# Attention of a hybrid layer: where the probabilities are normalised, how the maximum is negated, and when the sink's exponential is taken

## The chip, the cores and the metric

The kernel runs on one core of one Trainium2 chip. The metric is the device time of one execution in microseconds (us), lower is better. Three runs of the kernel before gave 2323.5, 2317.22 and 2328.41 us, median 2323.5 us.

## The reference, cut to what matters

The program is a two-layer encoder over 1024 frames of 1024 channels. Layer 0 has two head groups, sliding-window attention with sinks (8 query heads, 2 key heads, width 64) and a gated DeltaNet; layer 1 is a recurrent block; each is followed by a top-2 mixture of 32 experts. The change touches the attention alone, which computes:

```python
s = jnp.einsum('bnqkgd,bnjkd->bnkgqj', qc, kb) * (hd ** -0.5)
s = jnp.where(valid[None, :, None, None, None, :], s, -jnp.inf)
sink = sinks.astype(F32).reshape(kv, g)[None, None, :, :, None, None]
m = jnp.maximum(s.max(-1, keepdims=True), sink)
p = jnp.exp(s - m)
denom = p.sum(-1, keepdims=True) + jnp.exp(sink - m)
o = jnp.einsum('bnkgqj,bnjkd->bnqkgd', p / denom, vb)
```

Each chunk of 64 queries sees its own chunk of keys and the one before it: 128 keys.

## The kernel before, in words

`program` runs stages one after the other, each a block in which every engine has its own instruction list and which ends with a wait for all engines. The stage here is `attention` (line 559), called by `hybrid` between `delta_keys` (the keys of the DeltaNet) and `delta_net`. It treats 8 tiles of 128 queries (t = 0 to 7), all 8 heads in a tile, so a tile's scores are 128 partitions by 1024 values. Its lists are:

- TensorE, in each round t: the scores of tile t into two PSUM banks (`scores`, lines 609 and 613, which wait for the exponentials of tile t-2), the product with the values of tile t-2 (`values`, L636), the transposes of the probabilities of tile t-1 (`turn_p`, L621, which wait for the semaphore `normed`). The scores of tile t+1 therefore stand behind the transposes of tile t-1.
- VectorE, in each round t: `maxima(t)` (a reduction of the scores, L661, and three operations on 128x8: L662 scales and takes the maximum with the sink, L663 forms sink minus maximum, L664 negates the maximum), `normalise(t-1)` (L669 adds the sink's exponential to the sum, L670 the reciprocal, L671 multiplies the 128x1024 probabilities by it), and a share of another computation, `inverse.run(t)`: five steps of an elimination (two dependent `tensor_tensor` each, L900 and L902, both inputs of both in SBUF) that inverts 32x32 systems for the DeltaNet. All 31 steps are spread over rounds 0 to 6 (five a round, the last in round 6).
- ScalarE, in each round t: `exps(t)` (the exponential of the sink's gap, L688, then one exponential with a running sum for each head, L691), a copy of the finished output of tile t-2 (L705) and of the transposed probabilities of tile t-1 (L700). After the exponentials of tile 7 it also transposes the inverses (`inverse.turn`, L910).
- SyncE: loads for the elimination at the start, then it waits for the elimination's end, stores its result (L883), waits for ScalarE's transposed copy and for both stores, and issues the 16 loads of joins (L936) that the next stage begins with.
- GpSimd: one memset (L594).

`Steps.link` (L98) is a helper: it has VectorE wait for its own last operation by a semaphore. Three rotating slots hold the scores and the small values `mx` (slot row 0: maximum, 1: sink term, 2: sums, 3: reciprocal).

Of the kernel before, what the change touches and what calls it, by code (L numbers as in the profile page):

```python
# [15 lines left out]
ACT = mybir.ActivationFunctionType  # L16
# [5 lines left out]
P = 128  # L22
SEQ = 1024
D = 1024
NT = SEQ // P
# [3 lines left out]
A_HEADS, A_KV, A_HD = 8, 2, 64  # L29
# [529 lines left out]
def attention(m, qT, kT, v_tok, inverse, joins):  # L559
# [7 lines left out]
    with scope:  # L567
# [5 lines left out]
            ("scored", "masked", "maxed", "expsink", "exp", "normed"))  # L573
        turned, p_out, mixed, y_done = (sem(f"att_{x}") for x in ("p_turned", "p_out", "pv_done", "y_done"))
        s_dve, s_v, before = sem("att_dve"), sem("att_v_back"), sem("att_v_zero")
        raw = lambda t: ps[:, 2 * (t % 2):2 * (t % 2) + 2, :].rearrange("p b (h w) -> p (b h) w", w=P)

        with nc.Block() as block:
            @block.sync
            def _(sp):  # L580
                sp.dma_start(v_back[C:, :, :], v_tok[0:C, :, :]).then_inc(s_v, 16)
                sp.dma_start(v_back[0:C, 1:, :], v_tok[C:, 0:NT - 1, :]).then_inc(s_v, 16)
                inverse.load(sp)
                sp.wait_ge(joins.zero, 3)
                for t in range(2):
                    joins.load_near(sp, t)
                inverse.store(sp)
                sp.wait_ge(inverse.stored, 32)
                for t in range(2):
                    joins.load_blocks(sp, t)  # L590

            @block.gpsimd
            def _(pool):
                pool.memset(v_back[0:C, 0, :], 0.0).then_inc(before, 1)  # L594

            @block.tensor
            def _(pe):
                def scores(t):
                    if t >= 2:
                        pe.wait_ge(expd, t - 1)  # L600
                    for i in range(4):
                        for g in range(A_KV):
                            b = 64 * g
                            for half in range(2):
                                q = slice(t * P + C * half, t * P + C * (half + 1))
                                out = ps[C * half:C * (half + 1), 2 * (t % 2) + g, i * P:(i + 1) * P]
                                if t == 0 and half == 0:
                                    for part in range(2):
                                        pe.matmul(out[:, C * part:C * (part + 1)], qT[b:b + 64, i, q], kT[b:b + 64, 0:C],
                                                  start=True, stop=True)  # L610
                                else:
                                    first = t * P - C + C * half
                                    mm = pe.matmul(out, qT[b:b + 64, i, q], kT[b:b + 64, first:first + P], start=True, stop=True)
                    mm.then_inc(scored, 1)

                def turn_p(t):
                    pe.wait_ge(normed, t + 1)
                    if t:
                        pe.wait_ge(p_out, t)
                    for hd in range(A_HEADS):  # L620
                        mm = pe.transpose(ps[:, 4 + hd // 4, (hd % 4) * P:(hd % 4 + 1) * P], s[:, t % 3, hd, :], m.c(C_ID))  # L621
                    mm.then_inc(turned, 1)

                def values(t):
                    pe.wait_ge(p_out, t + 1)
                    if t == 0:
                        pe.wait_ge(s_v, 32)
                        pe.wait_ge(before, 1)
                    if t >= 2:
                        pe.wait_ge(y_done, t - 1)  # L630
                    out = ps[:, 6 + t % 2, :].rearrange("p (c w) -> p c w", w=P)
                    for g in range(A_KV):
                        for half, v in enumerate((v_back, v_tok)):
                            for odd in range(2):
                                q = slice(C * half, C * (half + 1))
                                mm = pe.matmul(out[C * odd:C * (odd + 1), 2 * g:2 * g + 2, q], v[:, t, 64 * g:64 * g + 64],  # L636
                                               pT[:, t % 2, 4 * g + odd:4 * g + 4:2, q], start=True, stop=True)
                    mm.then_inc(mixed, 1)

                for t in range(NT + 2):  # L640
                    if t < NT:
                        scores(t)
                    if t >= 2:
                        values(t - 2)
                    if 1 <= t <= NT:
                        turn_p(t - 1)

            @block.vector
            def _(v):
                steps = Steps(v, s_dve)  # L650
                sink = m.rows[:, R_SINK:R_SINK + 8]

                def maxima(t):
                    mt = mx[:, t % 3]
                    v.wait_ge(scored, t + 1)
                    if t == 0:
                        mask = m.cst[:, None, C_AMASK:C_AMASK + P].to_broadcast([P, A_HEADS, P])
                        steps.link(v.tensor_tensor(s[:, 0], raw(0), mask, ALU.add))
                        steps.link(v.tensor_reduce(mt[:, 0, :], s[:, 0], AX, ALU.max))
                    else:  # L660
                        steps.link(v.tensor_reduce(mt[:, 0, :], raw(t), AX, ALU.max))  # L661
                    steps.link(v.scalar_tensor_tensor(mt[:, 0, :], mt[:, 0, :], A_HD ** -0.5, sink, ALU.mult, ALU.max))  # L662
                    steps.link(v.tensor_tensor(mt[:, 1, :], sink, mt[:, 0, :], ALU.subtract))  # L663
                    v.tensor_scalar(mt[:, 0, :], mt[:, 0, :], -1.0, None, ALU.mult).then_inc(maxed, 1)  # L664

                def normalise(t):
                    mt = mx[:, t % 3]
                    v.wait_ge(expd, t + 1)
                    steps.link(v.tensor_tensor(mt[:, 2, :], mt[:, 2, :], mt[:, 1, :], ALU.add))  # L669
                    steps.link(v.reciprocal(mt[:, 3, :], mt[:, 2, :]))  # L670
                    v.tensor_tensor(s[:, t % 3], s[:, t % 3], mt[:, 3, :, None].to_broadcast([P, A_HEADS, P]), ALU.mult  # L671
                                    ).then_inc(normed, 1)

                for t in range(NT + 1):
                    if t < NT:
                        maxima(t)
                    if t:
                        normalise(t - 1)
                    inverse.run(v, steps, t)

            @block.scalar
            def _(act):
                def exps(t):
                    act.wait_ge(maxed, t + 1)
                    if t >= 3:
                        act.wait_ge(turned, t - 2)
                    mt = mx[:, t % 3]
                    act.activation(mt[:, 1, :], mt[:, 1, :], ACT.Exp).then_inc(expsink, 1)  # L688
                    for hd in range(A_HEADS):
                        src = raw(t)[:, hd] if t else s[:, 0, hd]  # L690
                        ins = act.activation(s[:, t % 3, hd], src, ACT.Exp, scale=A_HD ** -0.5,  # L691
                                             bias=mt[:, 0, hd:hd + 1], accum_out=mt[:, 2, hd:hd + 1])
                    act.wait_ge(expsink, t + 1)
                    ins.then_inc(expd, 1)

                def copy_p(t):
                    act.wait_ge(turned, t + 1)
                    if t >= 2:
                        act.wait_ge(mixed, t - 1)
                    act.activation(pT[:, t % 2].rearrange("p h w -> p (h w)"), ps[:, 4:6, :].rearrange("p b f -> p (b f)"),  # L700
                                   ACT.Copy).then_inc(p_out, 1)

                def copy_y(t):
                    act.wait_ge(mixed, t + 1)
                    act.activation(hT[:, 0:4, t * P:(t + 1) * P], ps[:, 6 + t % 2, :].rearrange("p (c w) -> p c w", w=P),  # L705
                                   ACT.Copy).then_inc(y_done, 1)

                for t in range(NT + 2):
                    if t < NT:
                        exps(t)  # L710
                    if t == NT - 1:
                        inverse.turn(act)
                    if t >= 2:
                        copy_y(t - 2)
                    if 1 <= t <= NT:
                        copy_p(t - 1)
# [1787 lines left out]
```

## Time and profile before

| what | value |
|---|---|
| median of three runs | 2323.5 us |
| the profiled execution's own time | 2325.35 us |
| its span from first to last instruction | 2323.5 us |
| TensorE busy in the span | 2148.4 us (92%) |
| VectorE busy | 1753.4 us (75%) |
| ScalarE busy | 1412.1 us (61%) |
| GpSimd busy | 497.4 us (21%) |
| mean granted TensorE clock | 0.951 |

Busy time is the time in which an engine had an instruction running. The attention stage lies between 328 and 402 us, 3% of the span; the expert stages take most of the rest. A row of the timeline gives start, duration, engine, line, operation, output and input with their sizes, a count, and in square brackets the idle time before it with the instruction that ended it.

### The profile page before, as it was taken

How to read it: one execution, taken by the hardware profiler on the slowest of the kernel's cores; microseconds unless marked ns; L12 is line 12 of the kernel's file. 1: busy time of each engine (PE TensorE's matmuls, PEld its weight loads, DVE VectorE, ACT ScalarE, POOL GpSimd, SP SyncE). 2: the span in 40 equal slices, each digit the busy share in tenths (PEclk: the TensorE clock that was granted, in tenths of full speed). 3: DMA queues.
4: the chain of work that ended last, by engine and by line, in shares of the span. 5: the costliest groups of instructions: out<-in, count | busy, mean ns of one | idle time of the engine just before them, and what ended most of it. 6: DMA issues, size and time to landing. Idle time of an engine off the chain costs nothing. (4 is left out here: it accounts for less than half of the span.)

```text
span 2323.5 us, 29920 instructions
## 1 busy us (share of the span) xinstructions
PE 2148.4 (92%) x10657; PEld 1748.6 (75%) x10657; DVE 1753.4 (75%) x1800; ACT 1412.1 (61%) x1511; POOL 497.4 (21%) x317
## 2 busy tenths in 40 slices
PE   8999866989989999999997899989899999999995
PEld 7777655868768888888884677768678888888872
DVE  5378866563689988999884785563789899899877
ACT  3344455253168788788874438753268878887862
POOL 0000030001124333333320001111213333333322
PEclk9999976999889999999998899999799999999997
DMA  4121011141079999999974231051189999999956
GB/s 155 46 73 37 27 30 50 28 184 46 28 288 392 377 384 392 393 387 395 387 296 174 83 118 29 26 233 42 63 322 392 382 387 393 382 399 388 389 223 238
DMA packets 133598, 526.10 MB, mean 226 GB/s; under 512 B 36592, under 2 KB 41104, under 8 KB 99728
## 3 DMA queue, kind: packets, MB, share of 16 engines
q1 hardware_dynamic: 114512, 491.46, 55.8%
q0 software_dynamic: 19008, 33.60, 3.8%
q8 instruction: 50, 0.82, 0.1%
q14 instruction: 28, 0.23, 0.0%
HBM read 505.32 MB, written 51.92 MB: 240 GB/s over the span
## 5 line engine op out<-in xcount | busy, mean ns | idle before, releaser
L2235 DVE TENSOR_TENSOR w_lo_e<-raw,w_hi_e 128x2048 fp32r<-128x2048 f32 x192 | 438.9, 2292 | 52.5 <-ACT w_hi_e L2184 47.7
L2184 ACT ACTIVATE w_hi_e<-raw 128x2048 fp32r<-128x2048 f32 x192 | 367.7, 1918 | 127.1 <-PE ps L1455 103.0
L1453 PE MATMUL ps<-w_hi_e,x_hi_e 128*128 128x512 f32 x1024 | 407.9, 398 | 16.8 <-DVE x_lo_e L2240 13.5
L1455 PE MATMUL ps<-w_hi_e,x_lo_e 128*128 128x512 f32 x1024 | 401.1, 392 | 0.0
L1454 PE MATMUL ps<-w_lo_e,x_hi_e 128*128 128x512 f32 x1024 | 400.6, 391 | 0.0
L2235 DVE TENSOR_TENSOR w_lo_e<-raw_more_e,w_hi_e 128x2048 fp32r<-128x2048 f32 x128 | 292.8, 2288 | 53.2 <-ACT w_hi_e L2184 49.9
L2184 ACT ACTIVATE w_hi_e<-raw_more_e 128x2048 fp32r<-128x2048 f32 x128 | 245.7, 1919 | 21.5 <-PE ps L1455 14.3
L2092 POOL DMA_INDIRECT expert_rows<-hT,idx_e x64 | 96.3, 1504 | 673.2 <-ACT hT L2198 673.2
L1453 PEld LDWEIGHTS ps<-w_hi_e,x_hi_e 128*128 128x128 f32 x1024 | 193.8, 189 | 56.2 <-DVE x_lo_e L2240 13.9
L1455 PEld LDWEIGHTS ps<-w_hi_e,x_lo_e 128*128 128x128 f32 x1024 | 193.4, 189 | 41.7
L1454 PEld LDWEIGHTS ps<-w_lo_e,x_hi_e 128*128 128x128 f32 x1024 | 194.0, 189 | 38.2
L1453 PE MATMUL ps<-w_hi_e,hid_hi_e 128*128 128x512 f32 x512 | 199.4, 389 | 3.4 <-ACT hT L2198 3.4
L1454 PE MATMUL ps<-w_lo_e,hid_hi_e 128*128 128x512 f32 x512 | 199.2, 389 | 0.0
L1455 PE MATMUL ps<-w_hi_e,hid_lo_e 128*128 128x512 f32 x512 | 199.2, 389 | 0.0
L2184 ACT ACTIVATE w_hi_e<-hT 128x2048 fp32r<-128x2048 f32 x64 | 123.2, 1926 | 48.0 <-PE ps L1455 48.0
L2235 DVE TENSOR_TENSOR w_lo_e<-hT,w_hi_e 128x2048 fp32r<-128x2048 f32 x64 | 146.3, 2286 | 0.0
L1581 POOL TENSOR_TENSOR h<-h,ln_o 128x1024 f32<-128x1024 f32 x16 | 38.2, 2389 | 406.9 <-DVE h L1733 406.9
L2076 POOL COPY idx_e<-src_idx 128x1 int32 (+1 forms) x64 | 113.2, 1768 | 3.7 <-DMA hT<-h_rows,src_idx 3.6
L1453 PEld LDWEIGHTS ps<-w_hi_e,hid_hi_e 128*128 128x128 f32 x512 | 96.1, 188 | 23.7 <-issue 3.8
L1455 PEld LDWEIGHTS ps<-w_hi_e,hid_lo_e 128*128 128x128 f32 x512 | 96.1, 188 | 20.0
L1454 PEld LDWEIGHTS ps<-w_lo_e,hid_hi_e 128*128 128x128 f32 x512 | 96.1, 188 | 19.8
L2088 POOL COPY idx_e<-dst_idx 128x1 int32 (+1 forms) x64 | 109.2, 1706 | 0.0
(439 smaller groups left out, 4361.9 us busy)
## 6 DMA issues: line engine op xcount, KB each, us to landing
raw<-in_moe_w_up SPq DMA_DIRECT2D x126, 1024.0 KB, 8.0
raw_more_e<-in_moe_w_down SPq DMA_DIRECT2D x64, 1024.0 KB, 7.7
raw_more_e<-in_moe_w_gate SPq DMA_DIRECT2D x62, 1024.0 KB, 7.1
hT<-in_moe_w_gate SPq DMA_DIRECT2D x62, 1024.0 KB, 7.0
raw<-in_moe_w_down SPq DMA_DIRECT2D x62, 1024.0 KB, 8.9
y_c<-expert_rows SPq DMA_DIRECT2D x32, 512.0 KB, 10.5
h_rows<-h SPq DMA_DIRECT2D x24, 512.0 KB, 2.7
w_ch<-in_w_ch SPq DMA_DIRECT2D x17, 512.0 KB, 3.6
```

The source lines that it names most:

```text
L1453: pe.matmul(out, lhs[0], rhs[0], start=start, stop=False)
L1454: pe.matmul(out, lhs[0], rhs[1], start=False, stop=False)
L1455: return pe.matmul(out, lhs[1], rhs[0], start=False, stop=stop)
L1581: pool.tensor_tensor(h[:, t, :], h[:, t, :], ln[:, 1, :], ALU.add).then_inc(ready, 1)
L2076: pool.tensor_copy(at, m.src_idx[:, bass.ds(b, 1)]).then_inc(idx_src, 1)
L2088: pool.tensor_copy(idx[:, j, 1:2], m.dst_idx[:, bass.ds(b, 1)]).then_inc(idx_dst, 1)
L2092: pool.indirect_dma_start(m.y_dram, bass.IndirectOffsetOnAxis(ap=idx[:, j, 1:2], axis=0), y[:, j, :], None, bounds_check=last_row, oob_is_ ...
L2184: act.activation(w_hi[:, p.split, :], ring[p.raw], ACT.Copy).then_inc(taken, 1)
L2235: v.tensor_tensor(w_lo[:, p.split, :], ring[p.raw], w_hi[:, p.split, :].bitcast(F32), ALU.subtract).then_inc(split, 1)
```

## The change

The multiplication by the reciprocal leaves VectorE (one 128x1024 `tensor_tensor`) and becomes eight `tensor_scalar` of 128x128 on GpSimd, one for each head. The negative maximum is formed in one operation from the negated sink, which is made once in row 4 of slot 0. The sink's term is formed on GpSimd, as sink plus negative maximum, and its exponential is taken behind the heads' exponentials; the semaphore `expd` now comes from it.

```diff
             @block.gpsimd
             def _(pool):
                 pool.memset(v_back[0:C, 0, :], 0.0).then_inc(before, 1)
+                def sinks(t):
+                    mt = mx[:, t % 3]
+                    pool.wait_ge(maxed, t + 1)
+                    pool.tensor_tensor(mt[:, 1, :], sink, mt[:, 0, :], ALU.add).then_inc(sunk, 1)
+                def normalise(t):
+                    mt = mx[:, t % 3]
+                    pool.wait_ge(shared, t + 1)
+                    for hd in range(A_HEADS):
+                        ins = pool.tensor_scalar(s[:, t % 3, hd], s[:, t % 3, hd], mt[:, 3, hd:hd + 1], None, ALU.mult)
+                    ins.then_inc(normed, 1)
+                for t in range(NT + 1):
+                    if t < NT:
+                        sinks(t)
+                    if t:
+                        normalise(t - 1)
...
             @block.vector
-                sink = m.rows[:, R_SINK:R_SINK + 8]
+                steps.link(v.tensor_scalar(below, sink, -1.0, None, ALU.mult))
...
-                    steps.link(v.scalar_tensor_tensor(mt[:, 0, :], mt[:, 0, :], A_HD ** -0.5, sink, ALU.mult, ALU.max))
-                    steps.link(v.tensor_tensor(mt[:, 1, :], sink, mt[:, 0, :], ALU.subtract))
-                    v.tensor_scalar(mt[:, 0, :], mt[:, 0, :], -1.0, None, ALU.mult).then_inc(maxed, 1)
-                def normalise(t):
+                    v.scalar_tensor_tensor(mt[:, 0, :], mt[:, 0, :], -A_HD ** -0.5, below, ALU.mult, ALU.min
+                                           ).then_inc(maxed, 1)
+                def shares(t):
                     mt = mx[:, t % 3]
                     v.wait_ge(expd, t + 1)
                     steps.link(v.tensor_tensor(mt[:, 2, :], mt[:, 2, :], mt[:, 1, :], ALU.add))
-                    steps.link(v.reciprocal(mt[:, 3, :], mt[:, 2, :]))
-                    v.tensor_tensor(s[:, t % 3], s[:, t % 3], mt[:, 3, :, None].to_broadcast([P, A_HEADS, P]), ALU.mult
-                                    ).then_inc(normed, 1)
+                    v.reciprocal(mt[:, 3, :], mt[:, 2, :]).then_inc(shared, 1)
...
             @block.scalar
-                    act.activation(mt[:, 1, :], mt[:, 1, :], ACT.Exp).then_inc(expsink, 1)
                     for hd in range(A_HEADS):
                         src = raw(t)[:, hd] if t else s[:, 0, hd]
-                        ins = act.activation(s[:, t % 3, hd], src, ACT.Exp, scale=A_HD ** -0.5,
-                                             bias=mt[:, 0, hd:hd + 1], accum_out=mt[:, 2, hd:hd + 1])
-                    act.wait_ge(expsink, t + 1)
-                    ins.then_inc(expd, 1)
+                        act.activation(s[:, t % 3, hd], src, ACT.Exp, scale=A_HD ** -0.5,
+                                       bias=mt[:, 0, hd:hd + 1], accum_out=mt[:, 2, hd:hd + 1]).then_inc(expsink, 1)
+                    act.wait_ge(sunk, t + 1)
+                    act.wait_ge(expsink, A_HEADS * (t + 1))
+                    act.activation(mt[:, 1, :], mt[:, 1, :], ACT.Exp).then_inc(expd, 1)
```

## Rows read from the trace of the kernel before

**Rows 1.** Busy time by engine in a stretch: bounds, length, busy (count), clock, DMA.
```profile
328.00:402.00 74.00, 40.83 (x480) 33.65 (x482) 49.78 (x124) 38.05 (x153) 0.20 (x1) 0.64 0.12 34
```

**Rows 2.** Waits between 326 and 404 us: who waited, for whom, total, times, longest.
```profile
PE ps L621 <- DVE scores L671: 25.4, 7, 10.4
...
DVE mx L661 <- PE ps L613: 4.5, 3, 3.1
```

**Rows 3.** Timeline of VectorE: round 1 of the stage, start of rounds 2 and 7.
```profile
338.95 1.23 DVE L661 TENSOR_REDUCE mx<-ps 128x8 f32<-128x1024 f32 x1
340.21 0.17 DVE L662 SCALAR_TENSOR_TENSOR mx<-mx,rows 128x8 f32<-128x8 f32 x1
...
340.62 0.17 DVE L664 TENSOR_SCALAR mx<-mx 128x8 f32<-128x8 f32 x1
340.70 0.16 DVE L669 TENSOR_TENSOR mx<-mx 128x8 f32<-128x8 f32 x1
340.89 0.20 DVE L670 RECIPROCAL mx<-mx 128x8 f32<-128x8 f32 x1
341.13 1.22 DVE L671 TENSOR_TENSOR scores<-scores,mx 128x1024 f32<-128x1024 f32 x1
342.27 0.31 DVE L900 TENSOR_TENSOR iv_part<-iv_a,iv_t 128x156 f32<-128x156 f32 x1
...
346.43 1.22 DVE L661 TENSOR_REDUCE mx<-ps 128x8 f32<-128x1024 f32 x1 [0.29 <-PE ps L613]
...
383.71 1.23 DVE L661 TENSOR_REDUCE mx<-ps 128x8 f32<-128x1024 f32 x1 [3.08 <-PE ps L613]
```

**Rows 4.** Timeline of TensorE: transposes and scores at either clock, the last transposes.
```profile
342.41 1.97 PE L621 MATMUL ps<-cst,scores 128*128 128x128 f32 x8 [10.36 <-DVE scores L671]
...
365.51 1.09 PE L621 MATMUL ps<-cst,scores 128*128 128x128 f32 x8 [2.06 <-DVE scores L671]
366.54 1.10 PE L613 MATMUL ps<-kT,qT 64*64 64x128 f32 x32
...
393.79 1.97 PE L621 MATMUL ps<-cst,scores 128*128 128x128 f32 x8
```

**Rows 5.** Timeline of ScalarE: the end of the stage.
```profile
388.43 2.00 ACT L910 ACTIVATE iv_a<-iv_t 128x1024 f32<-128x1024 f32 x1
...
398.89 0.60 ACT L705 ACTIVATE hT<-ps 128x512 f32<-128x512 f32 x1 [2.07 <-PE ps L636]
```

**Rows 6.** Timeline of SyncE's queue: the last issues of the stage.
```profile
393.08 7.45 SPq L936 DMA_DIRECT2D joins<-inverses  x16
```

**Rows 7.** The elimination's first line: durations in ns, minimum, median, maximum.
```profile
L900 DVE TENSOR_TENSOR iv_part<-iv_a,iv_t x31: 182/358/425, 336.1 to 380.2; 128x31 f32<-128x31 f32 x2, 128x60 f32<-128x60 f32 x2, 128x87 f32<-128x87 f32 x2, 128x112 f32<-128x112 f32 x2
```

**Rows 8.** GpSimd's instructions by form in the whole span: busy us, mean ns.
```profile
L2314 POOL TENSOR_TENSOR h<-h,ln_c 128x1024 f32<-128x1024 f32 x7 | 16.5, 2359 | 35.4 <-DVE h L2383 35.4
...
L815 POOL TENSOR_TENSOR dk_decay<-dk_decay,cst 128x512 f32<-128x512 f32 x8 | 10.2, 1273 | 9.3 <-ACT dk_decay L805 8.5 <-PE ps L770 0.9
...
L886 POOL MEMSET iv_t<- 128x1024 f32 x1 | 0.9, 947 | 0.0
...
L888 POOL MEMSET iv_t<- 128x32 f32 x1 | 0.2, 155 | 0.1
```

**Rows 9.** Timeline of GpSimd: copies of 128x1 in the expert stages.
```profile
787.05 1.83 POOL L2088 COPY idx_e<-dst_idx 128x1 int32 x1
...
1727.22 1.36 POOL L2076 COPY idx_e<-src_idx 128x1 int32<-128x1 int32 x1
...
2257.94 0.19 POOL L2088 COPY idx_e<-dst_idx 128x1 int32 x1
```

**Rows 10.** Timeline of VectorE at the first two of these copies.
```profile
786.55 2.29 DVE L2235 TENSOR_TENSOR w_lo_e<-raw_more_e,w_hi_e 128x2048 fp32r<-128x2048 f32 x1 [0.80 <-ACT w_hi_e L2184]
...
1726.24 6.69 DVE L2235 TENSOR_TENSOR w_lo_e<-raw,w_hi_e 128x2048 fp32r<-128x2048 f32 x3
```

More of the change, by code:

```diff
@@ L575, in attention @@
         s_dve, s_v, before = sem("att_dve"), sem("att_v_back"), sem("att_v_zero")
+        sunk, shared, s_pool = sem("att_sunk"), sem("att_shared"), sem("att_pool")
+        sink, below = m.rows[:, R_SINK:R_SINK + 8], mx[:, 0, 4, :]
         raw = lambda t: ps[:, 2 * (t % 2):2 * (t % 2) + 2, :].rearrange("p b (h w) -> p (b h) w", w=P)
@@ L677, in _ @@
                     if t:
-                        normalise(t - 1)
+                        shares(t - 1)
                     inverse.run(v, steps, t)
```

## The prediction

> **What bounds the kernel now.** First the busy time by stretch for the stage that the diff touches: 74.0 us, 3% of the span, in which no engine is full; VectorE leads with 49.8 us and the granted TensorE clock is 0.64 [rows 1]. So it is a chain through several engines, and the busy shares can't tell what an edit is worth. The waits name its links: TensorE's transposes wait 25.4 us for VectorE's multiplication L671, and VectorE's reduction waits for the scores only 4.5 us, three times [rows 2]. Then VectorE's timeline, round by round. I write T for the start of the reduction L661 in a round. In round 1, T is 338.95, the multiplication starts at T + 2.18 and ends at T + 3.40, the elimination starts at T + 3.32, and the next reduction starts at T + 7.48, after 0.29 us of waiting for scores [rows 3]. TensorE's transposes start 0.06 us after the multiplication [rows 3, 4]; with the scores behind them the next reduction could start 4.0 us later at the low clock (342.41 to 346.43), and about 2.1 us later at the high one (365.51 to 366.54 + 1.10) [rows 3, 4]. So two loops of nearly one length run through a round: VectorE's own (3.3 us of softmax plus ten elimination operations) and one of VectorE's first part, multiplication, transposes, scores. From the reduction of round 1 to that of round 7 six rounds take 383.71 - 338.95 = 44.76 us, 7.46 each [rows 3]. The second loop had 3.46 us up to the transposes, so at 7.46 it would close with 4.0 us for TensorE.
>
> What ends the stage is the other chain: ScalarE's copy L910 starts at 388.43, which is T + 4.72 in round 7; SyncE stores it and issues 16 loads from 393.08 to 400.53; ScalarE's last copy is done at 399.49, a microsecond before [rows 3, 5, 6]. So the end is T of round 7 plus a constant, and the whole question is how long the six rounds before it become. The next stage starts behind a wait for all engines; nothing in it can take the difference back.
>
> **The change, part by part.**
>
> *The small operations.* L663 and L664 go: 0.4 us between L662 and the point where L669 starts [rows 3]. Behind an operation that nothing waits for, the next starts 0.08 us before its end (340.62 + 0.17 to 340.70) [rows 3]. So the new round is: reduction to T + 1.26, L662's successor, L669 at T + 1.35, reciprocal at T + 1.54, done at T + 1.74; the elimination starts at T + 1.66 instead of T + 3.32. VectorE's own loop loses 1.66 us and is at most 1.66 + 10 x 0.47 = 6.4 us (0.425 for the longest operation and 0.045 between two) [rows 3, 7]. That loop no longer decides unless something holds it up. The one added negation of the sink runs before the first scores are there; nothing waits for it. Round 1 starts where it did, because the elimination's start in round 0 follows the landing of its input, not the softmax.
>
> *The scalings.* Eight `tensor_scalar` of 128x128 on GpSimd replace one operation of 1.22 us. The trace has no such form there. By its rows a two-input `tensor_tensor` costs (2359 - 1273)/512 = 2.12 ns an element and 0.19 us besides, so 0.46 us for 128 elements; that is the upper end. A memset, with no input, costs (947 - 155)/992 = 0.80 ns an element and 0.13 besides, so 0.23 us: the lower end [rows 8]. A scaling reads one tensor and one column; I take 0.30, nearer the memset. If nothing disturbs them the multiplication of a tile is done at T + 1.8 + 8 x 0.30 = T + 4.2 against T + 3.40: later, on the loop that now decides.
>
> *What disturbs them.* GpSimd's copy of a 128x1 column takes 0.19 us when VectorE is idle [rows 9]. In the expert stages the same copy takes 1.83 us at 787.05: it ends at 788.88, and VectorE's `tensor_tensor` with two inputs in SBUF ends at 788.84 [rows 9, 10]. I went through 120 copies in these stages: 114 of them end within 0.03 us of the point 0.05 us after such an operation. The copy of 1.36 us ends at 1728.58, 0.05 after the first of three that run back to back, so GpSimd gets its turn between two of them [rows 9, 10]. The elimination is made of exactly such operations, in a row, and it starts at T + 1.66, before GpSimd can. So scalings and elimination take turns: I expect each scaling to wait for one elimination operation.
>
> The Trainium skill ("SBUF — State Buffer", section "Who interferes with whom") says that a VectorE instruction with two SBUF inputs and a GpSimd instruction that reads SBUF exclude each other for the whole instruction, whichever came first. The rows agree for the case in which VectorE came first, with the 0.04 us above; no row shows a VectorE instruction held by GpSimd. By the rule VectorE waits too and the sum is the one of the forecast; if only GpSimd can be held, the last rival but one is nearer.
>
> *The sum of a round.* The first scaling starts when the first elimination operation is done. Each turn is 0.36 us of elimination (the median of L900) [rows 7] and the scaling's hold. Its cost besides the elements can pass under VectorE's operation, but no row shows that; I take the whole 0.30. Multiplication done at T + 1.66 + 8 x (0.36 + 0.30) + 0.05 = T + 7.0. Then 0.06 and TensorE. Of TensorE I take 3.7 us: the six intervals of before average 3.5 (20.9 in all; the ends are 4.0 and 2.1 [rows 3, 4]), and longer idle times before them should show the low clock more often. A round is 10.8 us, five rounds 53.8. Round 6 has only two elimination operations left, of 0.2 us: 1.66 + 0.4 + 8 x 0.30 + 0.1 + 3.7 = 8.3. Together 62.1 us against 44.76: +17.3 us. VectorE's own loop would be 6.4 + 8 x 0.30 = 8.8 us at most, below 10.8: it is not what decides. With 0.16 us a scaling (0.80 ns an element and 0.06) the sum is 6.7 us less, with 0.46 it is 7.7 us more.
>
> The skill ("GPSIMD Engine Reference", section "Engine selection") calls one-input operations roughly line-rate there and two-input ones twice as slow; that speaks for the memset's 0.23 us [rows 8], and by it the sum would be 17.3 - 48 x 0.07 = +14.0 us.
>
> *The exponentials.* The heads' exponentials start about 0.5 us sooner (0.4 for L663 and L664, 0.1 for the sink's that stood before them), and the sink's comes behind them with a wait for their end: ScalarE's copy L910 starts some 0.15 us sooner in round 7. GpSimd's `sinks(t)` stands before the scalings of tile t-1 in its list; it needs only L662's result at T + 1.43, and is over before the reciprocal. Behind `normalise` on VectorE and on GpSimd nothing else of this stage waits.
>
> *The tail.* The scalings of tile 7 meet no elimination. They are done at about T + 4.7 + 0.4 + 8 x 0.30 = T + 7.6; TensorE needs them at 393.79, T + 10.08 [rows 3, 4]: hidden up to 0.6 us a scaling. No DMA is issued differently.
>
> Total: 2325.35 (the profiled execution's own time) + 17.3 - 0.15 = 2342.5 us. That execution lies 1.85 above the median of the three runs, so 2341 on the runs' scale.
>
> **The rivals.**
>
> - *No interference* (chance 0.18). For it: each scaling is short and the copies that were held read another tile in another stage. Against it: 114 of 120. Six rounds of 1.8 + 2.4 + 0.06 + 3.5 = 7.76 us are 46.6, +1.8 us; with 0.23 us a scaling it is 43.2, 1.5 us faster than before. This is the case that is not slower: it decides if a scaling costs under 0.26 us with the elimination beside it. At 0.46 us it is +9.5. About 2325.
> - *GpSimd keeps the port for all eight* (0.13). Its queue is always full, so VectorE may wait for the whole row of eight. Multiplication done at T + 4.5, a round of 8.0 us by TensorE, and VectorE's loop becomes 1.66 + 4.5 + 2.4 = 8.6 in the long rounds. Together about 49.3, +4.5 us: 2328. No row speaks for or against it, except that GpSimd was the one that waited in every case.
> - *VectorE always wins* (0.13): the scalings start when the ten operations are over. Six rounds of 1.66 + 0.1 + 2.4 + 0.06 + 3.7 = 7.9 plus 52 operations x 0.40 = 21: 68.5, +23.5 us, 2347. Against it the copy that got in between at 1728.58; for it, that VectorE's gaps in the elimination are only 0.045 us.
> - *Taking turns*, the forecast: 0.56.
>
> **How the numbers follow.** A measurement of this kernel tells about 0.5% (11.6 us) from no change. Above that lie the forecast, if a scaling holds over 0.18 us (0.47 of its 0.56), all of "VectorE always wins" (0.13) and a little of the others (0.02): slower 0.62. Faster by more than that would need 11.6 us out of 44.76: 0.02. Same: 0.36. The range runs from 2327, between the first two rivals, to 2353, the last rival with scalings of 0.43 us; some 0.13 is left below and 0.05 above. The forecast's own range is 2334 to 2349.
>
> **What would show it.** Right: reductions L661 some 10 to 11 us apart in rounds 1 to 5 and about 8 in round 6; elimination operations alternating with scalings, with pauses of 0.2 to 0.4 us between them; TensorE's transposes waiting for GpSimd; the stage near 91 us. Wrong: elimination operations 0.4 us apart while scalings run (no interference), or a single pause of 2 us (GpSimd keeps the port), or scalings only behind the tenth (VectorE wins). Scalings far from 0.3 us move the result by 8 x 6 times the difference. If TensorE shows the high clock throughout, 1.5 us a round come off.

## The result, and the profile after

| | before | after |
|---|---|---|
| median of four runs each | 2321.99 us | 2346.4 us (2344.64 to 2349.31) |
| ratio, 95% interval | | 1.011 (1.0091 to 1.0129) |
| profiled execution, its span | 2325.35, 2323.5 us | 2345.37, 2343.6 us |
| six rounds, reduction of round 1 to that of round 7 | 44.76 us | 64.31 us |

The change makes the kernel 1.1% slower; 2341 was forecast. The rounds got 19.6 us longer where 17.3 were forecast, and the profiled executions differ by 20.0 us. The medians differ by 24.4 us (21.1 to 30.0 by the interval), where 17.5 were forecast; what lies beyond the rounds' 19.6 was not traced to a place. The sum came near, but not by all of the steps that were put down for it.

The waits of the changed stage, 326 to 425 us (who waited, for whom, total, times, longest). The transposes now wait for GpSimd, and the reduction, which had waited three times, waits in each of the rounds 2 to 7 [rows 2]:

```profile
PE ps L641 <- POOL scores L607: 46.7, 7, 14.3
...
DVE mx L681 <- PE ps L633: 30.5, 6, 8.4
```

VectorE's timeline: the reductions of rounds 1, 2, 3 and 7, parts of rounds 1, 2 and 4, and the next stage's first operation. In round 2 the loop that VectorE alone closes is over at 357.87, 3.6 us before the scores are there. The operations of the elimination take 0.55 us in the middle of the round, with 0.03 us between them, and so does a smaller one in round 4 (0.53 us):

```profile
339.67 1.23 DVE L681 TENSOR_REDUCE mx<-ps 128x8 f32<-128x1024 f32 x1
...
341.33 0.27 DVE L917 TENSOR_TENSOR iv_part<-iv_a,iv_t 128x156 f32<-128x156 f32 x1
...
350.83 1.23 DVE L681 TENSOR_REDUCE mx<-ps 128x8 f32<-128x1024 f32 x1 [5.24 <-PE ps L633]
...
352.49 0.35 DVE L917 TENSOR_TENSOR iv_part<-iv_a,iv_t 128x231 f32<-128x231 f32 x1
...
354.52 0.56 DVE L917 TENSOR_TENSOR iv_part<-iv_a,iv_t 128x247 f32<-128x247 f32 x1
355.11 0.55 DVE L919 TENSOR_TENSOR iv_t<-iv_t,iv_part 128x247 f32<-128x247 f32 x1
...
357.45 0.42 DVE L919 TENSOR_TENSOR iv_t<-iv_t,iv_part 128x255 f32<-128x255 f32 x1
361.45 1.23 DVE L681 TENSOR_REDUCE mx<-ps 128x8 f32<-128x1024 f32 x1 [3.58 <-PE ps L633]
...
378.06 0.53 DVE L917 TENSOR_TENSOR iv_part<-iv_a,iv_t 128x175 f32<-128x175 f32 x1
...
403.98 1.22 DVE L681 TENSOR_REDUCE mx<-ps 128x8 f32<-128x1024 f32 x1 [8.35 <-PE ps L633]
...
421.05 0.06 DVE L1119 MEMSET dn_eps<- 128x1 f32 x1 [11.96 <-PEq L580]
```

The same two operations of the elimination before, with the 0.42 and 0.34 us that are their own, and the next stage's first operation:

```profile
351.49 0.42 DVE L900 TENSOR_TENSOR iv_part<-iv_a,iv_t 128x247 f32<-128x247 f32 x1
...
368.69 0.34 DVE L900 TENSOR_TENSOR iv_part<-iv_a,iv_t 128x175 f32<-128x175 f32 x1
...
401.00 0.06 DVE L1102 MEMSET dn_eps<- 128x1 f32 x1 [10.72 <-PEq L578]
```

GpSimd's timeline in rounds 1, 2, 6 and 7 (start, duration of the whole group, count). Eight scalings take 5.24, 4.70 and 4.72 us; in round 7, where tile 6 and tile 7 follow each other without any elimination, sixteen take 9.33, so 0.583 us each:

```profile
341.51 5.24 POOL L607 TENSOR_SCALAR scores<-scores,mx 128x128 f32<-128x128 f32 x8
...
352.67 4.70 POOL L607 TENSOR_SCALAR scores<-scores,mx 128x128 f32<-128x128 f32 x8
...
395.44 4.72 POOL L607 TENSOR_SCALAR scores<-scores,mx 128x128 f32<-128x128 f32 x8
...
405.82 9.33 POOL L607 TENSOR_SCALAR scores<-scores,mx 128x128 f32<-128x128 f32 x16
```

TensorE's transposes in rounds 1 and 6 and the last ones. Those of rounds 1 to 7 all take 1.97 us, at a granted clock of 0.50 (1.2 of 2.4 GHz); before, one group took 1.09 us at a clock of 1.00 [rows 4] and three took 1.34 to 1.59 us at 0.64 to 0.76:

```profile
346.81 1.97 PE L641 MATMUL ps<-cst,scores 128*128 128x128 f32 x8 [14.33 <-POOL scores L607]
...
400.22 1.97 PE L641 MATMUL ps<-cst,scores 128*128 128x128 f32 x8 [5.74 <-POOL scores L607]
...
415.54 1.89 PE L641 MATMUL ps<-cst,scores 128*128 128x128 f32 x8
```

The end of the stage, SyncE's queue and then ScalarE. It answers to [rows 5, 6]:

```profile
413.13 7.44 SPq L953 DMA_DIRECT2D joins<-inverses  x16
```

```profile
408.55 1.93 ACT L927 ACTIVATE iv_a<-iv_t 128x1024 f32<-128x1024 f32 x1
...
419.68 0.60 ACT L722 ACTIVATE hT<-ps 128x512 f32<-128x512 f32 x1 [1.19 <-PE ps L656]
```

### The profile page after: what moved, and what is told of

It reads as the page before. It is cut to its first block and busy times, and to the rows that moved or that the text cites. A ratio compares the mean times of both kernels' runs of the same rounds, so it can differ in the third digit from the quotient of the medians.

```text
span 2343.6 us, 29972 instructions
## 1 busy us (share of the span) xinstructions
PE 2149.3 (92%) x10657; PEld 1751.2 (75%) x10657; DVE 1745.0 (74%) x1777; ACT 1413.2 (60%) x1511; POOL 537.2 (23%) x389
## 5 line engine op out<-in xcount | busy, mean ns | idle before, releaser
L2201 ACT ACTIVATE w_hi_e<-raw_more_e 128x2048 fp32r<-128x2048 f32 x128 | 245.7, 1919 | 19.4 <-PE ps L1472 14.3
```

Source lines behind the costliest of these rows:

```text
L2201: act.activation(w_hi[:, p.split, :], ring[p.raw], ACT.Copy).then_inc(taken, 1)
```

## The experiments

"Six rounds" below is always the distance of the reductions of rounds 1 and 7 in one profiled execution. For a measure of its scatter both kernels were profiled a second time. "TensorE's part" of a round is the time from the start of the transposes to the next reduction.

### Both kernels again

> The kernel before again, for a second look at its stage: where a stage's own scatter is. If the six rounds differ by under 0.5 us from the 44.8 of the first look, the 4.5 us that the kernel of the small operations alone showed less are its own, and were given back elsewhere; if they differ by 1 to 3 us (the transposes at the other clock in some rounds), part of it was the scatter of the clock.

> The changed kernel again, as a measure beside the others: 20 to 27 us above the kernel before, six rounds of 63.5 to 65 us, since the transposes and scores should show the low clock in every round again.

Six rounds: 44.28 us before (44.76 in the first profile), 63.64 after (64.31). Medians on this chip: before 2319.96 (17 runs), before again 2322.03 (ratio 1.0005, 0.999 to 1.002), after again 2341.78 (6 runs; ratio 1.0095, 1.0078 to 1.0112). These two kernels repeat their six rounds within 0.5 and 0.7 us; the single `tensor_tensor` below differs by 2.0 between its two profiles. The changed kernel's transposes took 1.97 us in every round again, but the scores behind them took 1.65 to 1.79 us in three rounds and not 1.98, so the clock was low in part of them only. The two profiled executions differ by only 14.7 us here, while the rounds differ by 19.4: the rest of the kernel scatters by about 5 us.

### Without the elimination

```diff
-        for j in range(5 * t, min(5 * t + 5, SUB - 1)):
-            self.eliminate(v, steps, j)
+        if 5 * t <= SUB - 2 < 5 * t + 5:
+            self.eliminate(v, steps, SUB - 2)
```

> This leaves the elimination's steps out except the last one (the inverses are then not computed), so that VectorE has no operation with two SBUF inputs beside the scalings. Own cost (a scaling takes 0.59 us by itself, my theory after the trace of the change): scalings start 0.59 us apart, the rounds 1 to 6 take 62 to 65 us between the reductions of round 1 and of round 7, as in the change (64.3). Taking turns (the forecast: each scaling waits for an elimination operation): scalings 0.30 us apart, the six rounds about 47 us.

The six rounds take 61.82 us, and the whole was 15.2 us above before (2333.26 and 2318.11, one run each). GpSimd's timeline, rounds 1 and 2:

```profile
338.41 4.68 POOL L607 TENSOR_SCALAR scores<-scores,mx 128x128 f32<-128x128 f32 x8
348.83 4.67 POOL L607 TENSOR_SCALAR scores<-scores,mx 128x128 f32<-128x128 f32 x8
```

0.584 us a scaling with nothing beside it, against 4.70 for the eight in round 2 of the change. So the loss is the scalings' own cost. Of the 2.5 us that the elimination adds to the six rounds, 1.0 lies before the transposes (40.4 us in all against 39.5) and 1.5 in TensorE's part (23.9 against 22.3); the second profile of the change has 40.4 and 23.3, so 0.6 of the 1.5 can be scatter.

### A constant instead of the column, and half the width

```diff
-  ins = pool.tensor_scalar(s[:, t % 3, hd], s[:, t % 3, hd], mt[:, 3, hd:hd + 1], None, ALU.mult)
+  ins = pool.tensor_scalar(s[:, t % 3, hd], s[:, t % 3, hd], 0.5, None, ALU.mult)
...
+  ins = pool.tensor_scalar(s[:, t % 3, hd, 0:C], s[:, t % 3, hd, 0:C], mt[:, 3, hd:hd + 1], None, ALU.mult)
```

> The eight scalings multiply by the constant 0.5 instead of by each row's own reciprocal (the probabilities are then not normalised). Cost of the column operand (a scaling must first fetch a column of 128 values from SBUF): scalings 0.3 us apart instead of 0.59, the six rounds about 50 us. Cost of any tensor_scalar on GpSimd: still 0.55 to 0.6 us apart, the six rounds 63 to 65 us.

> The eight scalings treat the first 64 of the 128 columns of each head (the other half stays unnormalised). A cost by the instruction: 0.50 to 0.54 us apart (0.8 to 1.5 ns an element), the six rounds 60 to 62 us. A cost by the element: 0.30 to 0.35 us apart, the six rounds about 52 us.

GpSimd's timeline in round 7, sixteen scalings without an elimination, first with the constant, then with half the width:

```profile
397.42 7.96 POOL L607 TENSOR_SCALAR scores<-scores 128x128 f32<-128x128 f32 x16
```

```profile
396.07 6.70 POOL L607 TENSOR_SCALAR scores<-scores,mx 128x64 f32<-128x64 f32 x16
```

0.498 and 0.419 us each, against 0.583. The column costs 0.085; the other 64 elements cost 0.164, so 2.57 ns an element, 0.33 us for 128; what is left is 0.17. Neither expectation held: it is not mainly the column, nor mainly a price of the instruction, but more than half is the elements. The six rounds fell to 59.9 and 56.1 us. The whole times (2338.36 and 2368.01, one run each) can't be compared: probabilities that are not normalised can change the routing, and with half the width the expert stages treat 66 blocks and not 64.

### Eight tensor_tensor, and a single one

```diff
-  ins = pool.tensor_scalar(s[:, t % 3, hd], s[:, t % 3, hd], mt[:, 3, hd:hd + 1], None, ALU.mult)
+  ins = pool.tensor_tensor(s[:, t % 3, hd], s[:, t % 3, hd], mt[:, 3, hd:hd + 1].to_broadcast([P, P]), ALU.mult)
```

> The change with eight tensor_tensor of 128x128 on GpSimd, the reciprocal's column repeated as their second input, in place of eight tensor_scalar. If the count of instructions is the price: 0.55 to 0.6 us apart as before, the six rounds 63 to 65 us. If the kind of instruction is: about 0.4 us apart (0.19 and 128 times 1.67 ns, from the single one's 1.90 us), the six rounds 54 to 57 us and the whole 8 to 10 us below the change.

GpSimd's timeline in rounds 3 and 7 (here the sixteen show as two groups, the first of them stands):

```profile
359.72 4.21 POOL L607 TENSOR_TENSOR scores<-scores,mx 128x128 f32<-128x128 f32 x8
...
397.24 2.90 POOL L607 TENSOR_TENSOR scores<-scores,mx 128x128 f32<-128x128 f32 x8
```

The kind of instruction is the price: 0.363 us each alone, and the six rounds fall to 57.1 us. The whole, 2335.08 in one run, is 6.7 us below the change where 8 to 10 were expected. And here the elimination does hold GpSimd: 4.21 us beside the elimination's longest operations, 0.526 each, in step with VectorE, whose operations start 0.53 to 0.54 us apart in that round. This is the cost by taking turns that was forecast for the scalings.

```diff
-  for hd in range(A_HEADS):
-      ins = pool.tensor_scalar(s[:, t % 3, hd], s[:, t % 3, hd], mt[:, 3, hd:hd + 1], None, ALU.mult)
-  ins.then_inc(normed, 1)
+  pool.tensor_tensor(s[:, t % 3], s[:, t % 3], mt[:, 3, :, None].to_broadcast([P, A_HEADS, P]), ALU.mult
+                     ).then_inc(normed, 1)
```

> One tensor_tensor of 128x1024 on GpSimd in place of the eight scalings. Own cost of eight short instructions: the single one takes 2.4 us as elsewhere in this kernel, the six rounds take about 6 x (4.3 + 0.06 + 3.6) = 48 us, and the whole is 14 to 17 us below the change. If the elimination's operations and a GpSimd instruction exclude each other for the whole instruction, one elimination operation of each round shows about 2.4 us more than its 0.3 to 0.42. If the elimination disturbs GpSimd instead: the tensor_tensor takes over 4 us and the six rounds over 55 us.

> The kernel of the one tensor_tensor on GpSimd again, timed in rounds. It showed six rounds of 43.4 us, 1.3 less than the kernel before (44.8). If these rounds are all that differs, the whole is 0 to 3 us below the kernel before; if something outside the stage differs, it is above.

The six rounds take 43.42 us in the first profile and 45.40 in the second, where 48 were expected: 2.4 us were taken for the instruction, and it takes 1.90 to 1.97. The 2.0 us between the two profiles lie in TensorE's part (20.7 and 22.6 us); the transposes of round 6 take 1.09 us in the first and 1.97 in the second. The first one's whole time was 2320.47 (one run), the second's median 2323.97 (12 runs; ratio to before 1.0013, 1.0000 to 1.0026), where 0 to 3 us less than before were expected: a miss by a few us, and nearly all of the change's loss gone. VectorE's timeline in round 2 of the first profile, then GpSimd's:

```profile
347.94 0.35 DVE L916 TENSOR_TENSOR iv_part<-iv_a,iv_t 128x231 f32<-128x231 f32 x1
348.33 1.98 DVE L918 TENSOR_TENSOR iv_t<-iv_t,iv_part 128x231 f32<-128x231 f32 x1
350.34 0.41 DVE L916 TENSOR_TENSOR iv_part<-iv_a,iv_t 128x240 f32<-128x240 f32 x1
```

```profile
348.11 1.94 POOL L606 TENSOR_TENSOR scores<-scores,mx 128x1024 f32<-128x1024 f32 x1
```

One operation of the elimination takes 1.98 us in place of 0.40. GpSimd's began at 348.11, while the one before it ran, and ended at 350.05; VectorE's own 0.4 us ended at 350.31. No row of before showed VectorE held; here it is, until GpSimd's instruction is over. The Trainium skill's rule ("SBUF — State Buffer", section "Who interferes with whom") says this exclusion works both ways, and the row agrees.

### The small operations alone, and the scalings alone

The first is the change with this undone, and GpSimd's `normalise` gone with it:

```diff
-                    v.reciprocal(mt[:, 3, :], mt[:, 2, :]).then_inc(shared, 1)
+                    steps.link(v.reciprocal(mt[:, 3, :], mt[:, 2, :]))
+                    v.tensor_tensor(s[:, t % 3], s[:, t % 3], mt[:, 3, :, None].to_broadcast([P, A_HEADS, P]), ALU.mult
+                                    ).then_inc(normed, 1)
```

> The change without its scalings: the multiplication is again one operation on VectorE, while the one-operation maximum, GpSimd's sink term and the sink's exponential behind the heads stay. My theory (all of the loss is the scalings): each round loses the 0.4 us of two small operations, the six rounds take 42 to 43 us (44.8 before, 64.3 with the change) and the whole is 1 to 3 us below the kernel before. Rival (moving the sink's exponential and term costs something): the six rounds are over 45 us and the whole is above the kernel before.

Six rounds of 40.29 us, 4 less than before in either profile, where 42 to 43 were expected. Of this, 2.4 us lie before the transposes (18.3 us against 20.7, 0.4 a round, as expected). The rest lies in TensorE's part (22.0 against 24.1 and 23.6), which moved by 2.0 between two profiles of one kernel above, so it can be the clock's scatter. The whole stayed where it was (2320.61, 12 runs, against 2320.59; ratio 0.9999, 0.9986 to 1.0013), where 1 to 3 us less were expected. The second is the kernel before with the opposite edit (reciprocal to `shared`, the eight scalings on GpSimd):

> The scalings alone, on the kernel before: maximum, sink term and sink's exponential stay as they were. My theory: the scalings' chain starts 0.4 us later in each round than in the change, the six rounds take 66 to 67 us (64.3 with the change, 44.8 before), the whole is 1 to 4 us above the change, 24 to 29 above the kernel before. Rival (the sink's exponential behind the heads is part of the loss): the whole is below the change.

66.81 us; median 2348.74 (4 runs; ratio 1.0114, 1.0091 to 1.0136), 7.0 above the change on the same chip where 1 to 4 were expected. The rounds, 66 to 67 us as expected, give 2.5 to 3.2 of it; where the rest comes from is not shown, and the intervals of the two ratios overlap. So the scalings alone make the whole loss, and the small operations take a little of it back.

### The shares ahead of the maxima

```diff
                 for t in range(NT + 1):
-                    if t < NT:
-                        maxima(t)
                     if t:
                         shares(t - 1)
+                    if t < NT:
+                        maxima(t)
                     inverse.run(v, steps, t)
```

This was done to the kernel of the small operations, and to that of the single `tensor_tensor` (there GpSimd's list has `normalise` ahead of `sinks` as well).

> As the small operations alone, with sum, reciprocal and multiplication of tile t-1 ahead of the maxima of tile t on VectorE, so that the transposes are off the deciding loop. VectorE's own loop decides: rounds of 3 us and the elimination, at least 6.4 us for the exponentials; the six rounds about 41.4 us, the whole 3 us below the kernel before.

> One tensor_tensor on GpSimd, with sum and reciprocal of tile t-1 ahead of the maxima of tile t. GpSimd then works beside the reduction, which reads PSUM, and not beside the elimination. If a GpSimd instruction holds up only VectorE operations with two inputs in SBUF: the reduction stays at 1.23 us, at most 0.7 us of the 1.9 us falls on an elimination operation, and rounds take about 6.2 us, the six 37 to 39 us, the whole 5 to 8 us below the kernel before. If it holds up any VectorE operation: the reduction shows 1.9 to 3 us and the six rounds about 42 us or more.

Six rounds of 41.26 and of 37.71 us, the second the shortest of all; 41.4 and 37 to 39 were expected. Medians 2323.85 (ratio 1.0012, 0.9996 to 1.0029) and 2321.78 (1.0009, 0.9992 to 1.0027), 12 runs each: neither is told from before, where 3 and 5 to 8 us less were expected. VectorE in a round of the second:

```profile
347.02 1.17 DVE L680 TENSOR_REDUCE mx<-ps 128x8 f32<-128x1024 f32 x1
348.23 0.87 DVE L681 SCALAR_TENSOR_TENSOR mx<-mx 128x8 f32<-128x8 f32 x1
349.03 0.39 DVE L916 TENSOR_TENSOR iv_part<-iv_a,iv_t 128x231 f32<-128x231 f32 x1
```

The reduction, whose input is in PSUM, runs at full pace beside GpSimd's 1.90 us (347.19 to 349.09), and the operation on 8 values behind it, with two inputs in SBUF, takes 0.87 us in place of 0.17: it is over when GpSimd is.

No version here beats the kernel before by more than the measurement can tell. In the profiles, stages that the edits don't touch scatter by more than was to be gained: from the memset that begins the routing of layer 0 to the one that begins its combination it took 746.5 and 749.3 us in the two profiles of before, 747.6 with the small operations alone, 742.5 with the shares first. Yet the three intervals reach down to 3.2, 0.9 and 1.9 us below before only, and from the reduction of round 0 to the next stage's first operation the profiled executions are 4.3, 1.7 and 5.9 us shorter or more (64.5, 67.1 and 62.8 us against 69.4 and 68.8; with the shares first, round 0 itself is 1.4 us longer). Either these profiled stages are shorter than usual, or something is given back outside them. Which of the two it is stays open.

## Why the prediction was right, and where not

**What decides.** Right. The stage ends a constant after the reduction of round 7: the next stage's first operation on VectorE is at 401.00 - 383.71 = 17.29 us behind it before, and at 421.05 - 403.98 = 17.07 after; 0.15 less was forecast, it is 0.22 (in the second profiles it is 17.30 and 17.58, so this constant holds to about half a microsecond). The 19.1 us by which the stage grew (89.7 against 70.6, from its first operation on scores to the next stage's first) are nearly the whole difference between the two profiled executions.

**Small operations.** Right as a step: the elimination starts at T + 1.66 (341.33 - 339.67), as worked out. Alone they bring the transposes 0.4 us nearer to the reduction in each round, 2.4 us in all.

**The price of a scaling.** Wrong, and outside its bounds. 0.30 was taken between 0.23 and 0.46; it is 0.583. The step that failed took a two-input `tensor_tensor` as the upper end for an operation with one tensor input. On GpSimd the two forms cost differently: 2.57 ns an element and 0.25 us for the one, 1.72 ns and 0.14 for the other (1.90 us for 1024 and 0.363 for 128 elements, with the column repeated). The Trainium skill's line that one-input operations run near line-rate on GpSimd ("GPSIMD Engine Reference", "Engine selection") would have taken the sum still lower; 0.583 us for 128 elements contradicts it here.

**Each scaling waits for an elimination operation.** Wrong as a cost: the step that failed is that GpSimd pays for the turns. The turns themselves are there: in the middle of rounds 2 to 4 the operations of the elimination start about 0.58 us apart, which is a scaling's length, whatever their own length is. But VectorE is the one that waits: 0.42 us become 0.55 in round 2 and 0.34 become 0.53 in round 4, while eight scalings take 4.70 to 4.73 us there and 4.67 without the elimination. VectorE has time to spare in these rounds (3.6 us of it in round 2), so its waits cost nothing. Nor do the two keep each other out for whole instructions here: a turn would then be 0.58 + 0.42 = 1.0 us long, and it is 0.58. Which part of a scaling holds VectorE was not tested. Only round 1 (5.24) and round 5 (4.98) show a loss of GpSimd's; in round 1 five operations of the elimination, from 342.51 on, keep their own 0.34 to 0.38 us. Short `tensor_tensor` of 0.363 us do pay (4.21 for 2.90), and a single long one holds an operation of 0.40 us until 1.98.

The rival "no interference" had the scalings' time nearly right, the price apart: with 0.583 its six rounds would be 6 x (1.8 + 4.67 + 0.06 + 3.5) = 60.2 us.

**So the forecast's turn of 0.66 us stood for a cost of 0.58.** That the two are so near is luck: with the measured 0.583 in place of 0.30 the forecast's own sum gives 62.1 + 48 x 0.283 = 75.7 us for the six rounds, 11 too many. In rounds 1 to 5 it put the transposes at T + 7.06; they came at 7.14, 6.60, 6.62, 6.59 and 6.87, 1.5 us less in all. Round 6 tells the two apart, since it has only two elimination operations: 8.3 us were forecast, 10.4 came. The pauses of 0.2 to 0.4 us between elimination operations, named as a sign of being right, did not come either; they are 0.03.

**TensorE's part.** 3.7 us were taken; rounds 1 to 5 show 4.02 each, 1.6 us more in all. TensorE now stands idle for 4.9 to 5.7 us before the transposes of rounds 2 to 6 (2.1 to 3.4 before the change), and the granted clock in them is 0.50. This cancels the 1.5 us. (In the second profile TensorE's part is 0.8 us more than forecast.) Together 53.8 forecast and 53.93 measured for five rounds: two errors of opposite sign.

**The tail.** The scalings of tile 7 were said to be hidden up to 0.6 us each. At 0.583 they just are: the last output copy ends at 420.28, SyncE's last issue at 420.57. GpSimd had first to finish those of tile 6, which the forecast had not counted: the last transposes start at T + 11.56, not by T + 10.08.

## What to carry to other kernels

Before work goes to GpSimd, find out what that very form costs there: a short run of the one instruction tells more than a neighbouring operation with more inputs. Then look at which loop the moved work stands in; here VectorE was relieved of 1.7 us a round and then stood idle, because the transposes, and behind them the next scores, waited for the slower engine. A prediction that hits the sum can still rest on the wrong mechanism, and a part of the trace where the two mechanisms differ (here round 6) shows it.

## What the runs showed of the hardware

- A `tensor_scalar` of 128x128 with a column operand on GpSimd takes 0.583 us, with a constant 0.498, of 128x64 0.419; a `tensor_tensor` of 128x128 with a repeated column takes 0.363.
- A `tensor_tensor` of 128x1024 on GpSimd takes 1.90 us when its second input is a repeated column, where those with two full inputs take 2.36 [rows 8].
- Beside back-to-back scalings of 0.583 us on GpSimd, VectorE's operations with two inputs in SBUF start 0.58 us apart, whether they need 0.42 or 0.34 us alone; the scalings themselves lose almost nothing (4.70 us for eight against 4.67).
- A VectorE operation of 8 values with two inputs in SBUF waits for a running GpSimd `tensor_tensor` (0.87 us for 0.17), a reduction from PSUM does not.
